# Moving the last h2 rows, the last token lists and the last one-hot products within the routing stage of a hybrid decoder layer

**Trace summary.** One profiled execution on the slowest core, in us unless ns is written; L12 is line 12 of the kernel. 1 busy time (PEld: TensorE's weight loads), 2 busy tenths in 40 slices (PEclk: granted clock), 3 DMA queues, 4 the chain that ended last, 5 costly groups with the idle time before them and its releaser, 6 DMA issues.

```text
span 495.1 us, 8491 instructions
## 1 busy us (share of the span) xinstructions
PE 473.8 (96%) x3318; PEld 325.9 (66%) x3318; DVE 290.2 (59%) x549; ACT 195.8 (40%) x406; POOL 143.3 (29%) x206
## 2 busy tenths in 40 slices
PE   8999999999999999999999999999789999999993
PEld 4888788888688788777888888889333333333340
DVE  4889878789977887866656852368522322222201
ACT  6644134695787777663333341010301121112120
POOL 1209726559084000000000000000446445552131
PEclk9999999999999999999999999999979999999998
DMA  8571362211221022024257890966999999999732
GB/s 309 79 221 39 74 194 75 86 51 35 87 85 59 29 64 65 0 65 127 82 139 279 287 382 5 395 281 238 403 396 387 365 380 376 372 387 371 212 66 56
DMA packets 62059, 94.09 MB, mean 190 GB/s; under 512 B 13274, under 2 KB 45114, under 8 KB 62018
## 3 DMA queue, kind: packets, MB, share of 16 engines
q1 hardware_dynamic: 53840, 69.31, 40.6%
q10 hardware_dynamic: 4242, 15.75, 8.0%
q0 software_dynamic: 3936, 8.47, 6.9%
HBM read 86.10 MB, written 10.49 MB: 195 GB/s over the span
## 4 chain that ended last, share of the span: by engine, by line
PE 72%; DVE 11%; SPq 4%; DMA 4%; ACT 4%; issue 2%; POOL 0%; POOLq 0%; DVEq 0%; ACTq 0%
PE pj L2269 14%; PE pj L1860 10%; PE pj L1862 10%; PE pj L1861 10%; PE m_both L2308 8%; SPq L591 2%; DMA arena_front<-h_rows,idx_all 2%; DMA h_rows<-arena_front 2%; DVE split L490 1%; PE pj L2282 1%; PE m_both L1860 1%; PE m_both L1862 1%; PE sc_both L1862 1%; PE sc_both L1860 1%; PE m_both L1861 1%
## 5 line engine op out<-in xcount | busy, mean ns | idle before, releaser
L1860 PE MATMUL pj<-h_high,split 128*128 128x512 f32 x192 | 76.7, 399 | 0.0
L1862 PE MATMUL pj<-h_high,split 128*128 128x512 f32 x192 | 74.9, 390 | 0.0
L1861 PE MATMUL pj<-h_low,split 128*128 128x512 f32 x192 | 74.8, 390 | 0.0
L683 POOL TENSOR_TENSOR rstd<-ssq,half_col 128x1 f32<-128x1 f32 x8 | 4.8, 601 | 199.7 <-DVE ssq L1164 186.8
L2269 PE MATMUL pj<-arena_front 128*32 128x512 f32 x408 | 55.5, 596 | 0.2 <-ACT arena_front L1096 0.2
L2269 PE MATMUL pj<-arena_back,arena_front 128*32 128x512 f32 x296 | 51.7, 605 | 0.0
L1763 DVE SCALAR_TENSOR_TENSOR arena_back<-pj,rate_all,arena_back 128x256 f32<-128x256 f32 x11 | 5.3, 484 | 78.7 <-ACT arena_back L1075 78.6
L490 DVE TENSOR_TENSOR split<-arena_front,split 128x2048 fp32r<-128x2048 f32 (+1 forms) x20 | 42.3, 2113 | 5.0 <-ACT split L471 5.0
L749 POOL DMA_INDIRECT arena_front<-h_rows,idx_quarters x40 | 40.3, 1008 | 16.5 <-issue 11.6
L1860 PEld LDWEIGHTS pj<-h_high,split 128*128 128x128 f32 x192 | 36.0, 188 | 9.6 <-issue 2.3
L471 ACT ACTIVATE split<-arena_front 128x2048 fp32r<-128x2048 f32 (+1 forms) x20 | 34.8, 1742 | 18.3 <-PE sc_both L1862 10.9
(11 more groups left out here) (337 smaller groups left out, 1025.1 us busy)
## 6 DMA issues: line engine op xcount, KB each, us to landing
arena_front<-in_w_expert_up_dram SPq DMA_DIRECT2D x18, 1024.0 KB, 15.9
arena_back<-in_w_expert_up_dram SPq DMA_DIRECT2D x14, 1024.0 KB, 24.1
arena_front<-in_w_in_dram SPq DMA_DIRECT2D x12, 1024.0 KB, 5.3
arena_back<-in_w_expert_down_dram ACTq DMA_DIRECT2D x11, 1024.0 KB, 11.8
arena_back<-in_w_expert_down_dram SPq DMA_DIRECT2D x5, 1024.0 KB, 7.9
arena_front<-in_w_out_dram SPq DMA_DIRECT2D x4, 1024.0 KB, 5.9
arena_back<-in_x_dram SPq DMA_DIRECT2D x4, 512.0 KB, 6.1
arena_front<-in_w_ssm_glu_gate_dram SPq DMA_DIRECT2D x8, 256.0 KB, 2.8
```

The source lines that it names most:

```text
L1860: pe.matmul(dst, sh, mh, start=first and i == 0, stop=False)
L1861: pe.matmul(dst, sh, ml, start=False, stop=False)
L1862: ins = pe.matmul(dst, sl, mh, start=False, stop=last and i == len(terms) - 1)
```

**Timings so far.**

| | before |
|---|---|
| time, median of 3 (us) | 495.4 (494.81 to 496.65) |
| profiled execution: its time, its span (us) | 496.82, 495.1 |
| busy in the span: PE, DVE, ACT, POOL | 96%, 59%, 40%, 29% |
| mean granted TensorE clock | 0.989 |
| share of the chain that ended last: PE, DVE, DMA | 72%, 11%, 4% |

**Reference program.**

```python
x = x + merged @ w_out[i]
h2 = rmsnorm(x, norm_ffn[i])
x = x + hierarchical_moe(h2, w_coarse[i], w_fine[i], w_expert_up[i], w_expert_down[i])

def hierarchical_moe(h, w_coarse, w_fine, w_up, w_down):
    ...
    coarse = softmax(t @ w_coarse)              # 4 groups, the best one is taken
    g_prob, g_idx = lax.top_k(coarse, 1)
    fine = (t @ w_fine).reshape(n_tok, 4, 4)[arange, g_idx]
    top_vals, top_idx = lax.top_k(fine, 2)      # 2 of its 4 experts
    top_w = softmax(top_vals) * g_prob
    ...
    gu = einsum('nd,edf->nef', t, w_up)
    act = silu(g_part) * u_part * gates
    return einsum('nef,efd->nd', act, w_down)
```

**Patch.** On DVE, the second half of the h2 rows of tile 3 (`gained(1, TT - 1)`) and its variance move from behind the last choice to ahead of the reading of batch 1's places. The reading of the token lists moves from behind the arithmetic of the shares to ahead of it. On PE, the last one-hot products (`first_rows(3)`) are cut in two halves: the first is placed ahead of the list product of batch 1, the second behind that of batch 2. No operation is added or removed.

```diff
             first_places(*BATCHES[1])
             turned2_piece(last, 1)
+            gained(1, TT - 1)
+            variance2(TT - 1)
             read_places(*BATCHES[1], 2)
             choose(*BATCHES[2])
             select_first(*BATCHES[1])
-            variance2(TT - 1)
-            gained(1, TT - 1)
             v.wait_ge(places_full, 3)
...
+            v.wait_ge(idx_full, 1)
+            mark(read_tokens())
+            for j in range(SUBS):
+                mark(read_shared_tokens(j))
+            settle()
+            v.sem_inc(first_idx, 1)
             link(tt(rates, choice, bc(rstd[:, TT:2 * TT].rearrange("p (k t o) -> p k t o", k=1, o=1), [P, 2, TT, NE]), ALU.mult))
             link(v.tensor_copy(shares[:, :, :, :, 2], rates))
...
             tt(shares[:, :, :, :, 1], counted, shares[:, :, :, :, 0].bitcast(F32), ALU.subtract).then_inc(shares_done, 1)
-            v.wait_ge(idx_full, 1)
-            mark(read_tokens())
-            for j in range(SUBS):
-                mark(read_shared_tokens(j))
-            settle()
-            v.sem_inc(first_idx, 1)
...
             pe.wait_ge(pick_done, 1)
             place_tokens(*BATCHES[0])
             first_rows(2)
+            first_rows(3, first_k)
             pe.wait_ge(pick_done, 2)
             place_tokens(*BATCHES[1])
-            first_rows(3)
             pe.wait_ge(pick_done, 3)
             place_tokens(*BATCHES[2]).then_inc(idx_full, 1)
+            first_rows(3, last_k)
```

**Estimate beforehand.** TensorE was taken to set the pace, waiting before round 1 on store and gather. 3.0 us from that chain plus 1.0 us of clock made 4.0 us, from 495.4 to 491.4 us, 80% range 489.6 to 493.3.

**Outcome.** New time over old: 0.9947, so faster.

The changed kernel took 493.68 us (median of 18 runs, 492.26 to 495.69). The kernel before took 496.41 us (median of 18 runs, 494.81 to 497.70, its first three among them), 1.0 us more than the 495.4 us of those three. The ratio is 0.9947, 95% interval 0.9937 to 0.9958: 0.53% faster, about 2.7 us, where 4.0 us were forecast. The time itself lies 0.4 us above the predicted range.

The account below looks back on a forecast made before the run.

Parts of the forecast that it names:

- which wait binds: Before round 1's turns: TensorE waits 4.6 us through the 8.33 us gather and 7.70 us store, not the lists.
- what slips is free: Shares slip to about 351.3 us, used at 355.2; round 2's gather starts 0.6 us later, its rows needed after round 1.
- starts 3.0 us earlier and lands near 348.2: Store of the last h2 rows: earlier start and landing, gather from near 349.3 us, TensorE idle 1.6 us instead of 4.6.
- strongest case against a gain: Full DMA: earlier store and gather queue behind expert weights, TensorE resumes at 360.7 us, 495.4 us; within 0.5% had chance 0.15.
- The clock term: Start of round 1: shorter TensorE idle time lets the granted clock fall less; counted as 1.0 us.
- up to another 1.7 us: Most that a short idle may give back in round 1's turns and first three matmul groups; half was counted.
- the first term: Store and gather ahead of round 1: the earlier h2 rows take 3.0 us out of the chain.

**Why the prediction was wrong in size and right in kind.**

**The main cause.** The gain comes from making the last half of the h2 rows of the last tile (tile 3) before DVE's choice of experts for that tile: it lets the last store of h2, on which the gather of rows for round 1 of the experts waits, start 3.05 us earlier. With the list reading and the one-hot products moved and these rows left where they were, the kernel took 496.70 us against 496.63 before, and nothing was gained. With the rows moved alone it took 495.33, ratio 0.9971. With both it took 493.68 against 496.41, ratio 0.9947. The moves belong together: once the store comes early, unmoved lists are what releases the gather, 0.4 us after the store. That does not account for all that the lists add. With the rows moved alone the gather started only 0.1 us later than with both, yet the ratio is 0.0024 worse, some 1.2 us. Its profiled run has a gather of 9.12 us instead of 8.21, and at one clock, 0.993 to 0.994, it took 494.55 us (median of 3) against the 493.7 of both. What makes that gather longer stays open.

**Right: which wait binds.** It was said that store and gather, not the lists, hold TensorE between its product with the shares (the gate values of the chosen experts) and the turning of round 1's gathered rows. Both traces show it, and the chain of waits runs through the same two transfers before and after.

**Right: what slips is free.** The shares were to end near 351.3 us, well ahead of their use at 355.2; they ended at 350.60 and are used at 354.41. The first gather of round 2 was to start 0.6 us later and started 0.8 us later (353.93 to 354.74). Counted from the last DVE instruction that both kernels have ahead of the moves, which comes 0.62 us earlier in the changed kernel, that is 1.4 us: its lists were ready when forecast, but it starts 0.86 us behind them, which was left out. It released no product of TensorE.

**Wrong: the store was taken to last as long as before.** The step was "starts 3.0 us earlier and lands near 348.2", with 7.70 us carried over. It took 9.11 us and landed at 348.98, or at 349.6 on the times of the kernel before (0.62 us later at the common instruction), 1.4 us after the forecast. That was no accident of one run: begun at the early place, with the weights as they are, it took 8.9, 8.86, 9.11 and 8.64 us in four kernels (the last with the other store of tile 3 issued later), and begun at the late place 7.70 and 7.64 us. So 3.05 us of earlier start became 1.63 us of earlier gather (12.91 to 11.28 us after the common instruction), and the idle time of TensorE fell from 4.6 us to 3.05 us and not to 1.6. The prediction named this as its strongest case against a gain: full transfer engines, with the earlier store behind the expert weights. It gave the store all of the lost time or none; the store lost about half of its 3 us.

What makes the store long are 8 MB of expert weights, asked for piece by piece on another queue from about 3 us ahead of it. With them held back until the store had landed it took 2.7 us; asked for at the moment of the store, 4.5 us; 3 us ahead, about 9 us. The other 512 KB store right behind it counts for little: with that one issued 6.8 us later, the store took 8.64 us. The Trainium skill, "DMA: Bandwidth & Descriptors", section "Queues, rings and completion order", says that each DMA engine takes turns between the queues that have work, a packet at a time. The trace of the changed kernel agrees once the store moves: from 345 to 349 us the weights have 52.3% of the engines and the stores 49.9%. Ahead of that lies a wait that the traces alone tell: with weights asked for ahead, the store's first packet starts 3.9 to 4.4 us after the store was asked for, while the weights have the engines to themselves; with none ahead it starts after 0.8 to 0.9 us. What holds the first packet is not shown.

Why the store takes 9.1 us when begun 3 us after the first weights and 7.7 us when begun 6 us after them is not settled either. The wait for the first packet differs by only 0.3 us (4.4 and 4.1 us), so most of the difference lies behind it. It is not the amount asked for ahead: when the 7.7 us store began, seven of the eight megabytes had been asked for and the eighth was being issued; when the 9.1 us store began, it was five and the sixth. No run changed that distance alone with the rest in place.

**The clock term: right cause, a matter of the single execution.** Half of "up to another 1.7 us", rounded up from 0.85 to 1.0 us, was counted for a granted clock that would fall less. The bound itself was right: with the clock kept at full, the turns and the first 56 products of round 1 took 7.62 us instead of 9.32. In the profiled run after, the clock still sat at 0.50 for most of 359.6 to 363.0 us, and these two took 9.22 us together instead of 9.32: 0.1 us. But the runs differ. The changed kernel's mean granted clock ran from 0.987 to 0.997 over its 18 runs, with the time along with it: 495.05 and 495.30 us at 0.987, a median of 493.7 at 0.993 to 0.994, and 492.48 at 0.996 to 0.997. One run does not fit, 495.69 us at 0.991. The median clock went up from 0.990 (20 later runs of the kernel before) to 0.9935. At one clock, 0.993, the kernel before took 495.23 us (median of 5 of its 35 later runs) and the changed one 493.65 (median of 6): 1.6 us, just what the gather came earlier. The other 1.1 us of the 2.7 would be what the clock gives on average, near the 1.0 that was counted. This split is an attribution from few runs, taken at different times, and says nothing finer than some tenths of a microsecond; that the average came near the 1.0 us is in part luck, as 0.85 to 1.0 us was half of a bound and not worked out.

That the clock falls because of the idle time, and that its low level is on the chain, was shown by filling the time. With ten unneeded products of the identity ahead of the turns the granted clock stayed at 1.00, the first 56 products took 6.22 us instead of 7.82, and the kernel took 492.19 us, ratio 0.9913, about the time of the changed kernel's own runs at the highest clock (492.48).

**The sum.** Forecast: 3.0 of store and gather and 1.0 of clock. Measured: 1.6 and, by the split above, about 1.1. The error of the gain is in the first term, mis-sized by 1.4 us because a transfer's length was carried to another moment of full transfer engines. The predicted 491.4 us also started from 495.4 us, the median of three runs; all 18 runs put the kernel before at 496.41 us, which adds 1.0 us to the miss of the time and nothing to that of the gain. Either error alone would have left the time inside the range of 489.6 to 493.3 us; the two together, 2.3 us, put it 0.4 us outside.

**What to carry to other kernels.**

The length of a small transfer on the critical path belongs to the moment it starts in, not to the transfer alone: before moving it, look at what the other queues have been given in the microseconds ahead, and price it with a bound from an idle stretch (2.7 us here) to a full one (9 us). These runs give no rule for the value between: 7.7 us came with more asked for ahead than 9.1 us did. Holding the bulk loads back for it is no free remedy where they fill the transfer engines for the next 100 us: it brought the gather 1.9 us earlier and cost 8.3 us of waiting for weights later, and asking for them only 3 us later already cost 3.9 us. An idle gap of TensorE costs its length and, in most of these traces, the low clock behind it, and where the gap can't be closed, a few unneeded products in it bring the second part back (about 1.5 us here).

**What the runs showed of the hardware that was not expected.**

- The same 512 KB store took 2.7, 4.5, 7.7 and 9.1 us in variants of one kernel, by when weight loads were asked for on another queue. Started 3 us earlier it took 1.2 to 1.4 us longer (8.86 to 9.11 us in three kernels, 7.64 and 7.70 us in two).
- Asked for behind weights of another queue, the store moved no packet for 3.9 to 4.4 us, and then had about half of the transfer engines. Asked for with none ahead, it moved its first packet after 0.8 to 0.9 us.
- The granted clock does not follow the length of an idle gap alone. After 1.8 us of idle time it fell to 0.50 in one kernel and stayed at 1.00 in another (weights asked for with the rows, weights held until the store had landed). After 3.05 us with a restart at 358.35 us it fell only near 359.6 us, when TensorE was at work again. The Trainium skill, "TensorE: Matmul & The Clock Gate", section "What's actually happening", says that the gate knows just two levels; the stretches agree, with 0.50 and 1.00 wherever they lie within one level.
- The gather of 128 rows, 512 KB, took from 8.19 to 9.12 us in these eight kernels, in no order that its start or the loads around it explain.
